# 64 gathered expert steps spread over the ctx routings and the gate build, with their v rows summed on TensorE

### Which function is being tuned?

```python
def chunk(hc):                                  # 128 tokens
    q = (hc @ w_query).reshape(128, 8, 2, 64)
    s = jnp.einsum('chpd,hpnd->chpn', q, sub_keys)         # 16 lists of 128 scores a token
    s_top, i_top = lax.top_k(s, 16)
    cand = (s_top[:, :, 0, :, None] + s_top[:, :, 1, None, :]).reshape(128, 8, 256)
    cand_id = (i_top[:, :, 0, :, None] * 128 + i_top[:, :, 1, None, :]).reshape(128, 8, 256)
    best, pos = lax.top_k(cand, 16)
    eid = jnp.take_along_axis(cand_id, pos, axis=-1)       # 8 x 16 = 128 experts a token
    gate = jax.nn.softmax(best, axis=-1)
    act = jax.nn.gelu(jnp.einsum('chkd,cd->chk', u_tab[eid], hc)) * gate
    return jnp.einsum('chk,chkd->cd', act, v_tab[eid])
...
x = x + gt2 * peer_ffn(modulate(rmsnorm(x, g_norm2[i]), sh2, sc2), ...)
ctx = ctx + cgt2 * peer_ffn(modulate(rmsnorm(ctx, g_norm2[i]), csh2, csc2), ...)
```

### What was edited?

Of x's 256 row steps, 48 are placed between the lists, heads and picks of the two ctx routings, 16 between the blocks of the gate build and 192 in the loop, where there were none, 5 and 251. The v rows of these first 64 steps are not added on VectorE: ScalarE writes a diagonal matrix of each step's 128 weights (six slots), and TensorE multiplies it with the gathered rows, two products of 512 columns, summing all 64 in two PSUM banks; the 65th step's add takes them from there into `acc`. For this the id transposes and the gate blocks move from PSUM banks 6 and 7 to 2 and 3. The gated one-hot rows of a block are made by eight VectorE instructions of 128 columns (compare, then multiply), where two of 1024 columns, a compare and a multiply, did it. The routing of x tile 1 in the loop takes one list or head per unit, where it took one in two units.

```diff
         NB, NQ = S // TB, HALF // FIRSTS
-        IN_BUILD = 5
+        IN_ROUTES, IN_BUILD = 48, 16
+        EARLY_ROWS = IN_ROUTES + IN_BUILD
+        SLOTS = 16 + H1 + 3
         UNITS = 12
...
         late = self.later_gates
+        diag = [hT[:, i // 2, (i % 2) * P:(i % 2 + 1) * P] for i in range(6)]
         act_, ids, keyrow = hT[:, 0:3, 0:S], hT[:, 3:6, 0:S], hT[:, 6, 0:NKEY]
...
+        assert EARLY_ROWS % RING == 0 and EARLY_ROWS <= COLS - RING
+
+        def steps_at_slot(r):
+            return r * IN_ROUTES // (2 * SLOTS)
+
         def steps_at_build(b):
-            return b * IN_BUILD // NB
+            return IN_ROUTES + b * IN_BUILD // NB
...
         def steps_at(e):
-            return IN_BUILD + e * (ALL - IN_BUILD) // NE
+            return EARLY_ROWS + e * (ALL - EARLY_ROWS) // NE
+
+        def rows_weighed(steps):
+            return max(0, (steps - 1) // RING * RING)
         turn_after = next(e for e in range(NE) if steps_at(e + 1) > COLS + RING - 1)
...
-        L_AT, L_STEP, SUMS_AT, H_AT, TAIL_AT = 2, 2, 35, 36, 53
+        L_AT, SUMS_AT, H_AT, TAIL_AT = 2, 18, 19, 28
         PICKED = 9
...
                     for i, x in enumerate((esel[:, 0, :], esel[:, 1, :], gate[:, 2 + j, :])):
-                        m = nc.tensor.transpose(ps[:, 6 + j, i * P:(i + 1) * P], x, ident[:])
+                        m = nc.tensor.transpose(ps[:, 2 + j, i * P:(i + 1) * P], x, ident[:])
                     m.then_inc(idturned.sem, 1)
+
+                def mix(first, last):
+                    for n in range(first, last):
+                        if n == 0:
+                            pe.wait_ge(hready.sem, 4)
+                        pe.wait_ge(diagd.sem, n + 1)
+                        pe.wait_ge(vs[n % RING].sem, 16 * (n // RING + 1))
+                        for b in range(2):
+                            m = nc.tensor.matmul(ps[:, 6 + b, :], diag[n % 6], gv[:, n % RING, b * 512:(b + 1) * 512],
+                                                 start=n == 0, stop=n == EARLY_ROWS - 1)
+                        m.then_inc(mixed.sem, 1)
...
                         for i in range(TB):
-                            m = nc.tensor.matmul(ps[:, 4 + 2 * (b % 2) + i // 4, (i % 4) * NKEY:(i % 4 + 1) * NKEY], hotB[:, b % 2, i, :],
+                            m = nc.tensor.matmul(ps[:, 4 - 2 * (b % 2) + i // 4, (i % 4) * NKEY:(i % 4 + 1) * NKEY], hotB[:, b % 2, i, :],
                                                  hotA[:, b % 2, i, :], start=True, stop=True)
                         m.then_inc(gfull.sem, 1)
+                        mix(rows_weighed(steps_at_build(b)), rows_weighed(steps_at_build(b + 1)))
...
                 def turn_acc(t):
-                    if t == 0:
-                        pe.wait_ge(gcopied.sem, 2 * NB)
-                    else:
+                    if t:
                         pe.wait_ge(added.sem, KD)
-                    pe.wait_ge(summed.sem, COLS * (t + 1))
+                    pe.wait_ge(summed.sem, COLS * (t + 1) - EARLY_ROWS)
                     for k in range(KD):
...
                         turn_ids(0)
+                    mix(rows_weighed(steps_at_slot(2 * SLOTS * u // UNITS)), rows_weighed(steps_at_slot(2 * SLOTS * (u + 1) // UNITS)))
                 columns(UNITS - 1)
...
                 build()
+                mix(EARLY_ROWS - RING, EARLY_ROWS)
                 for e in range(NE):
...
                 def gather_v(n):
-                    if n >= RING:
-                        pool.wait_ge(summed.sem, n - RING + 1)
+                    if n >= RING + EARLY_ROWS:
+                        pool.wait_ge(summed.sem, n - RING - EARLY_ROWS + 1)
+                        pool.sem_inc(slots.sem, 1)
+                    elif n >= RING:
+                        pool.wait_ge(mixed.sem, n - RING + 1)
                         pool.sem_inc(slots.sem, 1)
...
                     act.wait_ge(idturned.sem, j + 1)
-                    nc.scalar.activation(ids[:, :, j * P:(j + 1) * P], ps[:, 6 + j, 0:3 * P].rearrange("p (i t) -> p i t", i=3),
+                    nc.scalar.activation(ids[:, :, j * P:(j + 1) * P], ps[:, 2 + j, 0:3 * P].rearrange("p (i t) -> p i t", i=3),
                                          ACT.Copy).then_inc(idcopied.sem, 1)
...
                     for j in range(2):
-                        full = ps[:, 4 + 2 * (b % 2) + j, :].rearrange("p (t q i) -> p q i t", t=4, q=2 * NQ)
+                        full = ps[:, 4 - 2 * (b % 2) + j, :].rearrange("p (t q i) -> p q i t", t=4, q=2 * NQ)
                         o = leaving[:, b % 2].rearrange("p (q i t) -> p q i t", q=NQ, i=FIRSTS)
...
+                def diagonals(q):
+                    act.wait_ge(weighed.sem, q + 1)
+                    for n in range(q * RING, (q + 1) * RING):
+                        if n >= 6:
+                            act.wait_ge(mixed.sem, n - 5)
+                        nc.scalar.activation(diag[n % 6], ident[:], ACT.Copy, scale=wgt[:, q % 2, n % RING:n % RING + 1]).then_inc(diagd.sem, 1)
+
                 def gelu_rows(first, last):
                     for n in range(first, last):
+                        if n % RING == 0 and RING <= n < EARLY_ROWS:
+                            diagonals(n // RING - 1)
                         if n % RING == RING - 1:
...
                     if u == 6:
-                        exp_gate(2, 1)
                         copy_ids(0)
+                    first, last = (steps_at_slot(2 * SLOTS * x // UNITS) for x in (u, u + 1))
+                    if u % 6 == 5:
+                        shift_at = steps_at_slot(u // 6 * SLOTS + 16 + H1)
+                        gelu_rows(first, shift_at)
+                        exp_gate(2 + u // 6, 1 + u // 6)
+                        gelu_rows(shift_at, last)
+                    else:
+                        gelu_rows(first, last)
                 copy_columns(UNITS - 1)
-                exp_gate(3, 2)
                 copy_ids(1)
...
                     gelu_rows(steps_at_build(b), steps_at_build(b + 1))
+                diagonals(EARLY_ROWS // RING - 1)
                 for e in range(NE):
+                    if e == 0:
+                        act.wait_ge(mixed.sem, EARLY_ROWS)
                     gelu_all(e)
...
                 def route(t, nth):
+                    slot = (nth - 1) * SLOTS
                     dve.wait_ge(scored.sem, 16 * nth)
...
                         self.route_list(dve, routed, i)
+                        steps(steps_at_slot(slot + i), steps_at_slot(slot + i + 1))
                     self.route_sums(dve, routed, slice(0, H1))
...
                         self.route_head(dve, routed, h)
+                        steps(steps_at_slot(slot + 16 + h), steps_at_slot(slot + 17 + h))
                     self.route_shift(dve, shifted, t)
...
                         self.route_pick(dve, routed, i)
+                        steps(steps_at_slot(slot + 24 + i), steps_at_slot(slot + 25 + i))
                     self.route_gate(dve, routed, exped, t, nth)
...
                         dve.wait_ge(gfull.sem, NB)
-                    if e >= L_AT and (e - L_AT) % L_STEP == 0 and (e - L_AT) // L_STEP < 16:
-                        self.route_list(dve, routed, (e - L_AT) // L_STEP)
+                    if L_AT <= e < L_AT + 16:
+                        self.route_list(dve, routed, e - L_AT)
                     if e == SUMS_AT:
                         self.route_sums(dve, routed, slice(0, H1))
-                    if e >= H_AT and (e - H_AT) % 2 == 0 and (e - H_AT) // 2 < H1:
-                        self.route_head(dve, routed, (e - H_AT) // 2)
+                    if H_AT <= e < H_AT + H1:
+                        self.route_head(dve, routed, e - H_AT)
                     if e == TAIL_AT:
...
                         dve.wait_ge(keyed.sem, 16)
-                    o, keys = hotA[:, b % 2], keyrow.unsqueeze(1).to_broadcast([P, TB, NKEY])
-                    done(dve, v.tensor_tensor(o, keys, ids[:, 0, t:t + TB].unsqueeze(2).to_broadcast([P, TB, NKEY]), ALU.is_equal),
-                         made)
-                    v.tensor_tensor(hotB[:, b % 2], keys, ids[:, 1, t:t + TB].unsqueeze(2).to_broadcast([P, TB, NKEY]), ALU.is_equal)
-                    v.tensor_tensor(o, o, ids[:, 2, t:t + TB].unsqueeze(2).to_broadcast([P, TB, NKEY]), ALU.mult).then_inc(hot.sem, 1)
+                    for i in range(TB):
+                        v.tensor_scalar(hotA[:, b % 2, i, :], keyrow, ids[:, 0, t + i:t + i + 1], ids[:, 2, t + i:t + i + 1],
+                                        ALU.is_equal, ALU.mult)
+                    v.tensor_tensor(hotB[:, b % 2], keyrow.unsqueeze(1).to_broadcast([P, TB, NKEY]),
+                                    ids[:, 1, t:t + TB].unsqueeze(2).to_broadcast([P, TB, NKEY]), ALU.is_equal).then_inc(hot.sem, 1)
...
+                def weigh(q):
+                    s, c = q % 2, q * RING % COLS
+                    dve.wait_ge(gelud.sem, q + 1)
```

(29 more changed lines are left out.)

### What did one profiled run look like?

How to read it: one execution, slowest core, us unless ns; L and a number is a source line. 1 busy time by engine, 2 the same in 40 slices (tenths; PEclk the granted TensorE clock), 3 DMA queues, 4 the chain that set the end, 5 groups by cost and what they waited for, 6 DMA issues and landing times. The chain is left out here.

```text
span 4833.9 us, 44933 instructions
## 1 busy us (share of the span) xinstructions
PE 3764.7 (78%) x14778; PEld 2740.2 (57%) x14778; DVE 2513.5 (52%) x4845; ACT 600.1 (12%) x1598; POOL 1319.2 (27%) x1156
## 2 busy tenths in 40 slices
PE   7768996848998999967882444545999797998798
PEld 2344443247777787745771111214886686886587
DVE  0245326898878777754548878663534201333301
ACT  0232002021000000012210001101012101001200
POOL 0053000004555666623104777772000000000000
PEclk9878998889999999987995666767987899997699
DMA  6102421728999999950545999996841243752242
GB/s 233 46 7 85 128 67 68 279 64 317 415 416 397 399 416 416 415 209 24 182 146 218 367 380 368 409 399 242 306 148 47 105 156 114 260 183 81 87 148 96
DMA packets 512972, 1068.67 MB, mean 221 GB/s; under 512 B 28644, under 2 KB 282468, under 8 KB 512006
## 3 DMA queue, kind: packets, MB, share of 16 engines
q1 hardware_dynamic: 361192, 525.14, 30.5%
q0 software_dynamic: 147456, 536.94, 28.4%
q10 hardware_dynamic: 4128, 4.19, 0.3%
HBM read 1048.33 MB, written 17.83 MB: 221 GB/s over the span
## 5 line engine op out<-in xcount | busy, mean ns | idle before, releaser
L2138 PE MATMUL ps<-hT,wring 128*128 128x256 f32 x2816 | 621.9, 382 | 32.5 <-PEq L134 32.5
L1761 PE MATMUL ps<-gv,diag 128*128 128x512 f32 x512 | 299.7, 751 | 405.5 <-DMA gv<-in_v_tab,eid 299.7
L2138 PEld LDWEIGHTS ps<-hT,wring 128*128 128x128 f32 x2816 | 539.8, 192 | 108.8 <-issue 34.3
L1463 POOL DMA_INDIRECT gu<-in_u_tab,eid x256 | 303.5, 1185 | 935.8 <-DVE dots L1623 450.7
L1420 PE MATMUL ps<-hT,wring 128*128 128x256 f32 x2048 | 479.6, 388 | 65.0 <-DVE hT L1616 63.7
L1420 PEld LDWEIGHTS ps<-hT,wring 128*128 128x128 f32 x2048 | 387.2, 192 | 150.6 <-DVE hT L1616 98.1
L1411 PE MATMUL ps<-hT,wring 128*128 128x256 f32 x2048 | 463.7, 380 | 1.4 <-ACT G L1518 1.4
L1761 PEld LDWEIGHTS ps<-gv,diag 128*128 128x128 f32 x512 | 122.3, 247 | 581.3 <-issue 455.9
L1411 PEld LDWEIGHTS ps<-hT,wring 128*128 128x128 f32 x2048 | 389.7, 190 | 54.6 <-issue 1.6
L1867 DVE CUSTOM_DVE_ANT_0 junk<-gu,htok 128x1024 f32<-128x1024 f32 x256 | 313.7, 1225 | 142.0 <-DMA gu<-in_u_tab,eid 134.0
L1640 DVE SCALAR_TENSOR_TENSOR wring<-gv,wgt,wring 128x1024 f32<-128x1024 f32 x254 | 326.8, 1287 | 106.6 <-DMA gv<-in_v_tab,eid 99.6
(11 more groups left out here) (279 smaller groups left out, 4419.6 us busy)
## 6 DMA issues: line engine op xcount, KB each, us to landing
wring<-in_u_first SPq DMA_DIRECT2D x128, 512.0 KB, 9.0
wring<-in_v_tab SPq DMA_DIRECT2D x128, 512.0 KB, 6.7
lslot<-in_ada_w SPq DMA_DIRECT2D x32, 1536.0 KB, 10.8
wring<-in_ffn_w_gate SPq DMA_DIRECT2D x44, 1024.0 KB, 6.9
wring<-in_ffn_w_up SPq DMA_DIRECT2D x44, 1024.0 KB, 9.2
wring<-in_ffn_w_down SPq DMA_DIRECT2D x44, 1024.0 KB, 5.0
wring<-in_w_mod SPq DMA_DIRECT2D x12, 2048.0 KB, 7.6
wring<-in_w_in SPq DMA_DIRECT2D x48, 512.0 KB, 5.9
```

Source lines behind the costliest of these rows:

```text
L1463: nc.gpsimd.indirect_dma_start(gu[:, n % RING, :], None, ub, bass.IndirectOffsetOnAxis(ap=eid[:, n // COLS, n % COLS:n % COLS + 1], axis=0 ...
L1761: m = nc.tensor.matmul(ps[:, mixed_banks(t) + b, :], diag[:, s, i, :], gv[:, BYDVE + i, b * 512:(b + 1) * 512], start=first, stop=last)
L2138: m = nc.tensor.matmul(ps[:, 4 + 2 * s + n, q * S:(q + 1) * S], up_slot(s, q)[:, k, n * P:(n + 1) * P], hT[:, k, 0:S], start=k == 0, stop= ...
```

### How fast was the old version?

| what | value |
| --- | --- |
| median of 3 runs | 4864.16 us (4858.04 to 4864.78) |
| profiled execution | 4835.69 us, its span 4833.9 us |
| PE, DVE, ACT, POOL busy | 3764.7, 2513.5, 600.1, 1319.2 us |
| start of the stage (first score load), of the gate build (its first store), of the loop (first v load) | 846.27, 1003.97, 1122.99 us |
| first instruction of the dense residual after the loop | 2114.04 us |
| stretch 900 to 1000 us: PE, DVE busy; granted clock; GB/s | 68.40, 87.83 us; 0.84; 135 |
| stretch 1000 to 1100 us | 62.01, 98.01 us; 0.91; 90 |
| stretch 1300 to 1400 us | 92.92, 77.69 us; 0.98; 415 |
| VectorE 128x128 tensor-scalar in a routing (L1117) | 0.23 us |
| dense loop, VectorE's waits for gathered u and v rows | 106.0 and 97.5 us |

### What happened to the run time?

Slower: a run takes 0.95% more time than it did.

The changed kernel takes 4907.25 us (4905.19 to 4908.25), the one before 4861.1 us in the same comparison: a ratio of 1.0095, 95% interval 1.0078 to 1.0113. The change costs 46 us.

A forecast was written before the change was run, and what follows sets the result against it. VectorE was taken to set the routings and gate build, DMA and TensorE almost equally the loop, then TensorE alone. Terms +58 (routings), -10 (build) and -64 (loop) gave -16 us, so 4848 us, range 4805 to 4895.

The forecast's parts named there:

- Which limit the loop meets: Loop of 128 dense units: 150 us leave the DMA limit, but TensorE alone binds at about 925 us, so -64 us.
- The routings: Two ctx routings, 158 us before: VectorE gains 63 us of work, some 5 us of waits vanish, so +58 us.
- VectorE's added work: Routings: 48 dot products at 1.22 us and 0.08 us for each read of the sum add 63 us.
- the term for VectorE's waits: Routings: some 5 us of VectorE's waits for ScalarE vanish.
- fit only just beside: Routings: TensorE's added 112 us and loads needing about 195 us just fit beside VectorE's 215 us.
- the case that it named for a slower kernel: TensorE's queue and gather rings block each other: routings +90 us, build +5, about 4890 us; slower had 0.31.
- frees nothing in the loop: Loop: the sums taken off VectorE free nothing there, as TensorE alone bounds it.
- The gate build: Build, 119 us before: 29 us saved in 32 blocks, eleven more steps cost 14, TensorE's rows some waits: -10 us.
- The token instructions of 128 columns: Gate build: about 0.19 us each in a row, eight replacing two 1.22 us passes, saving 0.9 us per block.
- DMA traffic in the routings: Routings: some 80 MB of loads and gathers need about 195 us at 415 GB/s.

### Why was the prediction wrong?

Forecast were 16 us less (4848, range 4805 to 4895); measured were 46 us more, 4907.25 against 4861.1 us, ratio 1.0095 (1.0078 to 1.0113). The main cause: 48 row steps (gathers, dot product, weighted row) in the routings are more than the loop can give back. Between 24 and 48 of them, the 24 more save 7.9 us in the loop and cost 84.1 us in the routings: 30.4 us of VectorE's work and 49.1 us more of its wait for a short result of ScalarE. With 24 steps there instead of 48, and so 40 rows summed on TensorE instead of 64, the kernel took 4821.84 us, ratio to the kernel before 0.9939 (0.9923 to 0.9956).

- **Which limit the loop meets: right, but the gain was sized too low.** It was said that the loop would run from the DMA limit onto TensorE's, and win less than the 150 us of removed traffic. It did: 991.1 to 901.2 us, TensorE busy 891.6 of the last 901 us, DMA down from 407 to 379 GB/s. The forecast was -64, measured -90. The size came from adding the busy times of the two product groups, 463.7 and 479.6 us, to 943; they overlap at their edges, and the windows show TensorE busy 913 us in that loop. The waits had also stretched the second group, which fell to 464.7 us. The trace of the kernel before had the pace itself: in ten units near the start of its loop TensorE was busy without a gap (69 of 69 us, at a granted clock of 1.00), 6.91 us a unit, which makes 884 us for 128. What was not drawn from this limit is the main thing: once TensorE is the limit, the next steps taken out of the loop are worth almost nothing (24 of them 7.9 us).

- **The routings: +58 forecast, +116.6 measured; this is the step that turned the sign.** (With +58 and the other two parts as measured, the sum would be -13 us.) VectorE's added work was right (63 us, measured 61.2). TensorE's was put too high: 112 us, measured 92 (44 of the 48 rows fall into the stage). What failed is the term for VectorE's waits: it had 5 us of them vanish and no new ones, and 55.8 us of idle time were added. VectorE needs a 0.2 us gelu after every four dot products, and ScalarE has it behind the copy of a modulation row, which stands behind TensorE's product, its loads and four weighted rows. VectorE waited 56.0 us for ScalarE in six stretches of up to 17.7 us. With ScalarE's gelu put ahead of the row copy, and no work altered, that wait was 5.3 us, the routings took 242.1 us and the kernel 4867.17 us. In kernels that left out seven eighths of TensorE's modulation products, or of the loads of their weights, the routings took 241.9 and 247.4 us. The forecast had weighed TensorE, DMA and VectorE each against the stage's length ("fit only just beside"), found that each would fit, and left the coupling of the engines to the case that it named for a slower kernel, in which the routings grow by 90 us; measured were +117. That case named TensorE's queue and the gather rings, and not the place of the gelu in ScalarE's program; its terms (+90, +5, -64) add up to 4895 us, not 4890, and the measured time lies above both.

- **Even without that wait it isn't a gain.** In the kernel with the gelu first VectorE still works 60.6 us more in the routings (195.8 us against 135.2), and waits 20.5 us for gathers at 339 GB/s; it stays at 1.0035 (1.0021 to 1.0050) of the kernel before. Its routings take 84.4 us more than those of the kernel before and its build 17.4, against 90.2 us less in the loop. The forecast said that taking the v rows' sum off VectorE frees nothing in the loop, and that holds: VectorE idled 231 us there before and 301 after. What the sum on TensorE is worth in the routings, where VectorE would otherwise have to add the moved rows at 1.3 us each, no run shows.

- **The gate build: -10 forecast, +18.8 measured.** One size and one wait were missed. The token instructions of 128 columns were to take 0.19 us each in a row and took 0.267 us (63.5 us for 238), so a block saves 0.31 us, not 0.9. The trace of the kernel before had two 128-column instructions in a row, 0.27 us from start to start:

```profile
904.88 0.23 DVE L1117 TENSOR_SCALAR bhi<-bpos 128x128 uint32<-128x128 uint32 x1
905.15 0.23 DVE L1118 TENSOR_SCALAR bhi<-bpos 128x128 uint32<-128x128 uint32 x1
```

  With the wide instructions put back VectorE's work in the build was 124.0 us instead of 114.1. The Trainium skill, "VectorE: DVE Perf Modes", section "The TRN2 errata", says that a fixed cost is paid per instruction and advises tiles of 512 elements or more; the trace agrees in direction, as the columns of the 128-column instructions cost 2.1 ns each and those of the 1024-column ones 1.2 (1222 ns), though the two are different operations. The wait, of which the forecast had 5 us in all: VectorE's idle time in the build rose from 7.6 to 22.9 us. TensorE takes the weighted rows four at a time, 7.1 us, and with two one-hot buffers VectorE stands behind it, 4.2 us in one stretch. In a kernel that left out all but 8 of each 512 columns of these rows, with VectorE's work the same, the build fell from 137.8 to 124.0 us.

- **DMA traffic in the routings: about right.** 80 MB were expected to need 195 us; the stage moved 298 GB/s, and 339 once the gelu no longer held it. The Trainium skill, "DMA: Bandwidth & Descriptors", section "Measured (HBM→SBUF, 128 partitions, SWDGE, issued from GpSimd)", has 425 GB/s for large loads by one core while the other of its pair is idle, and about 358 GB/s for each when both stream. This kernel runs on one core, and the trace agrees with the first: 407 GB/s over the loop of the kernel before, 415 and 416 in most of its slices.

### What carries over to other kernels?

When work is moved out of a stage with two nearly equal limits, compute at how many moved pieces the second limit takes over, and move no more: here the first 35 steps taken out of the loop gave 82 us, the next 24 gave 7.9 us and cost 84. An estimate from the trace before would have said so: 128 units at TensorE's 6.91 us are 884 us, in which 415 GB/s move 367 MB; the dense tables and stored gates take 142 MB of it, and the rest is enough for 214 steps of 1.05 MB, so the 251 of the kernel before were 37 too many. Adding up each engine's busy time says whether work fits, not whether it flows: look in every engine's program for a short result that another engine waits for (here 0.2 us of gelu) and see what stands ahead of it. A long burst on an in-order engine stalls the engine that feeds it once the buffers between them are full (here two, against 7.1 us); whether more buffers would have removed the stall was not run. Nor were two kernels that the argument points to: 24 steps with the gelu ahead of the row copy, and fewer than 24 steps.

### What did the runs show of the hardware?

- The mean duration that the profile gives for an instruction is not its cost when like ones follow each other: independent 128-column VectorE instructions of 348 ns mean take 267 ns each (238 in 63.5 us), while 1024-column ones of 1222 ns mean show nearly none of this (30 in 36.6 us).
- In two kernels with routings of the same length, TensorE's granted clock (a mean over the stretch) was lower where TensorE was less busy, and the stage was no longer for it: with an eighth of the products TensorE was busy 141 of 242 us in the routings at a granted clock of 0.74; with all of them, in the same 242 us with the gelu first, 195 us at 0.87.
